# MLP of a hybrid decoder step: weight tiles multiplied as loaded in fp32 instead of split into high and low fp32r parts

## The edit

Every tile is treated as mode F was: TensorE waits for the load and multiplies `raw_c` by `a2_f` or `uT_f` in fp32. The modes, the copies to `hi_c`, the subtractions on GpSimd, and the high and low parts of the tokens are gone. ScalarE writes the turned hidden values straight to `uT_f`. A slot of `raw_c` is loaded again once VectorE has made its two sample operations (as before) and TensorE its products.

```diff
-MODE_UP0, MODE_UP, MODE_DN = "FFPP", "FFPF", "PPPP"
...
-                    if MODES[o] == "F":
-                        sp.wait_ge(mlp_done, o + 1)
-                    else:
-                        sp.wait_ge(m_lo[MODES[o]], parts_by(MODES[o], o))
+                    sp.wait_ge(mlp_done, o + 1)
...
-            for j in PARTS:
-                if j == PARTS[2]:
-                    pool.wait_ge(mix_ready, 1)
-                    pool.wait_ge(out_done, 6 * 16)
-                if MODES[j] == "P":
-                    mlp_low(pool, j)
...
-            act.wait_ge(a2_f_ready, 2)
-            act.activation(a2_hi[:, :], a2_f[:, :], ACT.Copy).then_inc(a2_hi_ready, 1)
...
-                if j + AHEAD in PARTS:
-                    high(j + AHEAD)
...
-                    act.activation(uT_hi[:, HALF * (side % 2):HALF * (side % 2 + 1)], PS[:, 5 + side % 2, :], ACT.Copy).then_inc(uT_hi_ready, 1)
+                    act.activation(uT_f[:, HALF * (side % 2):HALF * (side % 2 + 1)], PS[:, 5 + side % 2, :], ACT.Copy).then_inc(uT_ready, 1)
...
-                    dve.wait_ge(a2_hi_ready, 1)
-                    dve.tensor_tensor(a2_lo[:, :], a2_f[:, :], a2_hi[:, :].bitcast(F32), ALU.subtract).then_inc(a2_lo_ready, 1)
...
-                side = SIDE_AT.get(j - 1)
-                if side is not None:
-                    dve.wait_ge(uT_hi_ready, side + 1)
-                    ss = slice(HALF * (side % 2), HALF * (side % 2 + 1))
-                    dve.tensor_tensor(uT_lo[:, ss], PS[:, 5 + side % 2, :], uT_hi[:, ss].bitcast(F32), ALU.subtract).then_inc(uT_lo_ready, 1)
...
-                if MODES[j] == "F":
-                    mlp_loaded(pe, j)
-                    last = run(raw, a2_f, True, True)
-                else:
-                    hi, lo = hi_c[part(j)], lo_c[part(j)]
-                    x_hi, x_lo = (a2_hi, a2_lo) if up else (uT_hi, uT_lo)
-                    pe.wait_ge(m_hi, PARTS.index(j) + 1)
-                    run(hi, x_lo, True, False)
-                    run(hi, x_hi, False, False)
-                    pe.wait_ge(m_lo[MODES[j]], parts_by(MODES[j], j))
-                    last = run(lo, x_hi, False, True)
+                mlp_loaded(pe, j)
+                last = run(raw, a2_f if up else uT_f, True, True)
```

More of the change, by code:

```diff
@@ L59 @@
 POS = {t: j for j, t in enumerate(STREAM)}
-MODE_UP0, MODE_UP, MODE_DN = "FFPP", "FFPF", "PPPP"
-MODES = [(MODE_DN if t[0] == "dn" else MODE_UP if t[1] else MODE_UP0)[t[2]] for t in STREAM]
-PARTS = [j for j, m in enumerate(MODES) if m != "F"]
-N_RAW, N_PART = 8, 8
+N_RAW = 8
 SIDE_AT = {POS["up", _c + 1, 1] if _c + 1 < NCH else POS["dn", NCH - 2, 1]: _c for _c in range(NCH)}
@@ L139, in splits @@
     return sum(not own(i) for i in range(n + 1))
-def parts_by(mode, j):
-    return MODES[:j + 1].count(mode)
 def hymba_share(nc, xT, xN_d, lnr, prm_d, real, win, wo, wup, wdn, tab_d, cache_k, cache_v, cache_lf, conv_in, ssm_in,
@@ L285, in hymba_share @@
         raw_c = place("raw_c", [P, N_RAW, D], ACT_AT)
[L287 to L290, removed]
         CK_AT = RING_A + 28672
         a2_f, u_f, h_n, junk = (place(t, [P, D], CK_AT + 4096 * i) for i, t in enumerate(("a2_f", "u_f", "h_n", "junk")))
-        a2_hi, a2_lo, uT_hi, uT_lo = (place(t, [P, D], X_AT + 4096 * i, F32R) for i, t in enumerate(("a2_hi", "a2_lo", "uT_hi", "uT_lo")))
+        uT_f = place("uT_f", [P, D], X_AT + 8192)
         u_n, acc_d = (place(t, [P, 2, HALF], X_AT + 16384 + 4096 * i) for i, t in enumerate(("u_n", "acc_d")))
@@ L341, in hymba_share @@
             "wo_done", "wo_sums", "h_ready", "sq2_ready", "sums2_ready", "ss2_made", "std2_ready", "a2_ready"))
-        a2_turned, a2_f_ready, a2_hi_ready, a2_lo_ready = (sem(s) for s in ("a2_turned", "a2_f_ready", "a2_hi_ready", "a2_lo_ready"))
+        a2_turned, a2_f_ready = sem("a2_turned"), sem("a2_f_ready")
         mlp_in = [sem(f"mlp_in{i}") for i in range(N_RAW)]
-        m_hi, m_lo = sem("m_hi"), {"P": sem("m_lo_pool"), "V": sem("m_lo_dve")}
         samp_step, u_sums, us_ready, dn_sums = sem("samp_step"), sem("u_sums"), sem("us_ready"), sem("dn_sums")
-        mlp_done, relu_done, u_ready, u_turned, uT_hi_ready, uT_lo_ready = (sem(s) for s in (
-            "mlp_done", "relu_done", "u_ready", "u_turned", "uT_hi_ready", "uT_lo_ready"))
+        mlp_done, relu_done, u_ready, u_turned, uT_ready = (sem(s) for s in (
+            "mlp_done", "relu_done", "u_ready", "u_turned", "uT_ready"))
         rs2_ready = sem("rs2_ready")
@@ L386, in weight @@
             return raw_a[:, r % 3], hi, lo, raw_in[r % 3], 16 * (r // 3 + 1)
[L388 to L396, removed]
         def mlp_loaded(eng, j):
             eng.wait_ge(mlp_in[j % N_RAW], 16 * (j // N_RAW + 1))
[L401 to L405, removed]
         def wait_used(eng, n):
@@ L945, in _ @@
             act.activation(OQ[:, :, :], OQ[:, :, :], ACT.Exp, scale=-0.5).then_inc(ors_ready, 1)
[L947 to L950, removed]
             def squared(i, f):
@@ L964, in deviations @@
                 act.activation(st2[:, 5:6], PS[:, 7, 48 + i:49 + i], ACT.Sqrt, scale=1.0 / D, bias=eps[:, :]).then_inc(std2_ready, 1)
-            AHEAD = 4
             act.wait_ge(x6_ready, NT)
             act.wait_ge(s_made, NT)
-            for j in PARTS:
-                if j < AHEAD:
-                    high(j)
             act.activation(arow[:, 2, 1:2], eps[:, :], ACT.Sqrt)
@@ L1416, in _ @@
                 mlp_loaded(dve, j)
-                if j + 1 < len(STREAM) and MODES[j + 1] == "V":
-                    mlp_low(dve, j + 1)
                 w = raw_c[:, j % N_RAW, :]
@@ L1794, in side @@
                 if c >= 2:
-                    pe.wait_ge(uT_lo_ready, c - 1)
+                    pe.wait_ge(uT_ready, c - 1)
                 for i in range(PER):
@@ L1806, in _ @@
                 if not up and i == 0:
-                    pe.wait_ge(uT_lo_ready, c + 1)
+                    pe.wait_ge(uT_ready, c + 1)
                 def run(w, x, first, end):
@@ L1820, in _ @@
                     pe.wait_ge(a2_f_ready, 1 + i // 2)
-                    if MODES[j] != "F":
-                        pe.wait_ge(a2_lo_ready, 1)
-                if MODES[j] == "F":
-                    mlp_loaded(pe, j)
-                    last = run(raw, a2_f, True, True)
-                else:
-                    hi, lo = hi_c[part(j)], lo_c[part(j)]
-                    x_hi, x_lo = (a2_hi, a2_lo) if up else (uT_hi, uT_lo)
-                    pe.wait_ge(m_hi, PARTS.index(j) + 1)
-                    run(hi, x_lo, True, False)
-                    run(hi, x_hi, False, False)
-                    pe.wait_ge(m_lo[MODES[j]], parts_by(MODES[j], j))
-                    last = run(lo, x_hi, False, True)
+                mlp_loaded(pe, j)
+                last = run(raw, a2_f if up else uT_f, True, True)
                 last.then_inc(mlp_done, 1)
```

## The program it belongs to

```
h = x + mix @ w_o
u = relu(rmsnorm(h, ln2) @ w_up)        # w_up 1024 x 4096
y = rmsnorm(h + (u * u) @ w_down, ln_f) # w_down 4096 x 1024
```

## Where the time went without the edit

| What | Value |
|---|---|
| Time, median of 3 runs | 656.56 us (653.69 to 656.57) |
| Profiled execution, span of its slowest core (2) | 661.4 us |
| Profiled execution, spans of all cores | 644.4 to 661.4 us |
| PE busy | 526.3 us, 80% of the span |
| DVE busy | 409.5 us, 62% |
| POOL busy | 242.6 us, 37% |
| ACT busy | 238.3 us, 36% |

### One profiled run, no edit

The page is one execution under the profiler, slowest core; times in us unless marked ns, Lnnn a source line. Parts: engine busy times, 40 slices in busy tenths (PEclk is TensorE's granted clock), DMA queues, the critical chain, the costliest instruction groups (busy, mean ns, idle before and its releaser), DMA issues.

```text
span 661.4 us, 7797 instructions; the slowest of 8 cores (644.4 to 661.4 us)
## 1 busy us (share of the span) xinstructions
PE 526.3 (80%) x3000; PEld 451.4 (68%) x3000; DVE 409.5 (62%) x593; ACT 238.3 (36%) x337; POOL 242.6 (37%) x145
## 2 busy tenths in 40 slices
PE   0139986998998999999996995999769657865864
PEld 0039986987998989898986994985446434643554
DVE  0698585556467243535011372237799999999996
ACT  1654426666345633132213211124243224223421
POOL 2135211113200261111107725472075468456751
PEclk9998996999999999999999796599698789777967
DMA  5801100222458541001406535656056546754620
GB/s 133 224 32 33 64 11 22 63 64 65 113 167 263 160 128 33 33 1 67 93 1 208 161 97 160 192 206 254 21 187 211 169 161 203 213 185 150 203 96 32
DMA packets 59294, 80.67 MB, mean 122 GB/s; under 512 B 15964, under 2 KB 43760, under 8 KB 59256
## 3 DMA queue, kind: packets, MB, share of 16 engines
q1 hardware_dynamic: 50904, 72.54, 35.4%
q0 software_dynamic: 1536, 4.21, 2.0%
q10 hardware_dynamic: 6816, 3.41, 1.7%
HBM read 71.19 MB, written 8.96 MB: 121 GB/s over the span
## 4 chain that ended last, share of the span: by engine, by line
DVE 41%; PE 37%; issue 7%; ACT 6%; DMA 6%; another core or an unknown queue 2%; SPq 0%; DVEq 0%; ACTq 0%
DVE acc_u L1371 14%; DVE acc_d L1371 7%; PE PS L1609 6%; PE PS L1610 6%; PE PS L1614 6%; DVE acc L1096 4%; DMA x_all<-xT 3%; DVE x_all L1030 2%; DMA bv_d<-nat 2%; DVE acc_o L1316 2%; DVE acc_u L1369 1%; PE PS L1508 1%; PE PS L1668 1%; PE PS L1692 1%
## 5 line engine op out<-in xcount | busy, mean ns | idle before, releaser
L405 POOL TENSOR_TENSOR lo_c<-raw_c,hi_c 128x1024 fp32r<-128x1024 f32 x41 | 110.3, 2712 | 93.0 <-ACT hi_c L950 93.0
L1609 PE MATMUL PS<-act_hi,hi_a 128*128 128x342 f32 x384 | 127.1, 335 | 0.9 <-ACT hi_a L731 0.9
L1610 PE MATMUL PS<-act_lo,hi_a 128*128 128x342 f32 x384 | 123.1, 325 | 0.0
L416 POOL TENSOR_TENSOR lo_a<-raw_a,hi_a 128x1024 fp32r<-128x1024 f32 x16 | 41.5, 2594 | 213.8 <-ACT hi_a L731 213.8
L1371 DVE SCALAR_TENSOR_TENSOR acc_u<-raw_c,a2s,acc_u 128x512 f32<-128x512 f32 x56 | 96.1, 1717 | 2.8
L1609 PEld LDWEIGHTS PS<-act_hi,hi_a 128*128 128x128 f32 x384 | 74.2, 193 | 2.1 <-issue 2.0
L1610 PEld LDWEIGHTS PS<-act_lo,hi_a 128*128 128x128 f32 x384 | 74.4, 194 | 1.0 <-issue 1.0
L950 ACT ACTIVATE hi_c<-raw_c 128x1024 fp32r<-128x1024 f32 x41 | 42.3, 1053 | 79.3 <-DMA raw_c<-wup 52.3
L1614 PE MATMUL PS<-act_hi,lo_a 128*128 128x342 f32 x384 | 68.5, 321 | 0.0
L1815 PE MATMUL PS<-hi_c,uT_lo 128*128 128x512 f32 x64 | 27.3, 517 | 48.5 <-DVE uT_lo L1436 48.5
L1614 PEld LDWEIGHTS PS<-act_hi,lo_a 128*128 128x128 f32 x384 | 62.3, 190 | 0.0
(11 more groups left out here) (334 smaller groups left out, 1034.7 us busy)
## 6 DMA issues: line engine op xcount, KB each, us to landing
raw_c<-wup SPq DMA_DIRECT2D x32, 512.0 KB, 4.2
raw_c<-wdn SPq DMA_DIRECT2D x32, 512.0 KB, 4.4
raw_a<-win SPq DMA_DIRECT2D x23, 512.0 KB, 4.8
x_all<-xT SPq DMA_DIRECT2D x3, 1368.0 KB, 21.4
wo_t<-wo SPq DMA_DIRECT2D x8, 512.0 KB, 10.4
spare_a<-win SPq DMA_DIRECT2D x6, 512.0 KB, 7.4
kn_d<-nat SPq DMA_DIRECT2D x4, 512.0 KB
kn_g<-kn_d SPq DMA_DIRECT2D x8, 256.0 KB, 5.0
```

The lines of the kernel that those rows point to most:

```text
L405: eng.tensor_tensor(lo_c[i][:, :], raw_c[:, j % N_RAW, :], hi_c[i][:, :].bitcast(F32), ALU.subtract).then_inc(m_lo[mode], 1)
L416: eng.tensor_tensor(lo, raw, hi.bitcast(F32), ALU.subtract).then_inc(w_lo_done, 1)
L1609: pe.matmul(out, hi[:, k, 0:m], act_hi[:, k, cs], start=(k == 0), stop=False)
L1610: pe.matmul(out, hi[:, k, 0:m], act_lo[:, k, cs], start=False, stop=False)
```

## Forecast, written ahead of the run

The prediction took VectorE's sample multiply-adds, stretched by GpSimd's subtractions, as the bound. Savings of 56.1 us in the stage, 5.8 ahead and 1.5 after, 63.4 together, from the 656.56 median gave 593.2 us, range 586 to 608.

## Measured

Faster: a run takes 9.9% less time than it did.

The changed kernel takes **592.55 us** in its profiled execution (span 590.8 us on core 1, the slowest) and 591.75 in another; the kernel before, run on the same chip, has a median of 656.52 (653.69 to 656.57). The ratio is **0.901**, 95% interval 0.896 to 0.906: faster by 64 us. In three of its five runs one or two pairs of cores were granted a mean clock of about 0.91 in place of 0.96 and took some 28 us longer, so that the median of all five, 617.49, is not used here.

The account below looks back on a forecast made before the run.

Parts of the forecast that it names:

- GpSimd's subtractions were paid for on VectorE: MLP stage: VectorE multiply-adds last as long as GpSimd subtractions beside them; without these, 0.76 us each, at most 12.2 per eight tiles.
- The third of the prediction's three payments: MLP stage: TensorE waits for uT_lo behind stretched samples in VectorE's queue, 48.5 us in all; counted within the stage's saving.
- TensorE's sum at full clock: MLP stage: TensorE becomes the bound; 64 tiles x 1.715 us plus column sums, transposes and a small sum make 119.7 us.
- The clock: MLP stage: dense work is granted 0.98 of the clock, against 0.80 before, so the stage takes 122.1 us.
- The loads: MLP stage: 56 later tiles need 2.0 us or 262 GB/s each; this fits with 2% to spare, costing nothing.
- The rival built on that margin: MLP stage: loads become the bound at 229 GB/s; stage 135.8 us, kernel 607; chance 0.10.
- the slots cover the loads: MLP stage: eight raw_c slots leave a load about 12 us from issue to use, against 4.2 us to land.
- The head: Ahead of the MLP stage, from the output projection: first weight product starts near 468.8 instead of 474.56, 5.8 us saved.
- The tail: After the MLP stage: last column sums cost 1.9 us instead of 3.57 straight after dense products; 1.5 us saved.
- The rule of the limiter: MLP stage: current limiter holding dense matmuls at 13/16 clock gives stage 147.3 us, kernel about 618; prediction kept 0.98 instead.
- VectorE slow because of the loads: Rival, MLP stage: something other than GpSimd, such as loads, stretches VectorE's samples; kernel 647 us, chance 0.03.
- Half clock: Rival, MLP stage: TensorE granted 0.50 of the clock throughout; stage 239 us, kernel some 713, slower than before; chance 0.03.

Follow-up runs that it names:

- Experiments 1 and 2: First: kernel before, GpSimd's subtractions cut from 1024 to 64 columns, 580.53 us. Second: changed kernel plus 41 idle GpSimd subtractions that nobody waits for, 654.73 us.
- experiment 3: Changed kernel with VectorE instead of ScalarE writing uT_f, in the queue place where uT_lo stood: 593.19 us, ratio 0.900.
- experiment 4: Changed kernel without the second 512 columns of each up tile's product on TensorE, loads and samples kept: 571.09 us.
- the kernel with sixteen split tiles: Changed kernel with two of a chunk's four up tiles (16 of 64) split again, low parts made by GpSimd: 614.76 us.

## Review

### Why the prediction was right, and where it was not

*GpSimd's subtractions were paid for on VectorE: right.* The multiply-adds took the 0.75 us that the earlier trace rows showed for the time without GpSimd. Experiments 1 and 2 show it from both sides: shortening the subtractions gives more than the whole gain, putting them back idle takes all of it. The third of the prediction's three payments, TensorE's wait for uT_lo, was no cost of its own: it was VectorE's stretched samples as TensorE saw them (experiment 3). The Trainium skill (SBUF — State Buffer, "SBUF: two separate sides") calls the port pair that VectorE and GpSimd share an exclusive lock, held for a whole instruction. The trace agrees in that one engine stands still for the other: each 2.69 us subtraction cost VectorE 1.95 us; but one multiply-add of 0.75 was still done per subtraction, so a block over the whole 2.69 is not shown.

*TensorE's sum at full clock: right, 0.85 us short.* 119.7 was forecast, 120.55 measured. A period of 518.85 - 503.83 = 15.02 us is 32 records of 0.429 and 1.28 for sums and transposes, where 1.20 was put down.

*The clock: a term mis-sized.* "The changed stage is dense, so I take 0.98" gave 122.1 us; the stage was granted 1.00 and took 1.5 us less. The row was a mean over a stretch that is not dense throughout: TensorE was busy for 225.52 of its 240 us. From 250 to 330 us, where the same trace has it busy for all 80 us, it was granted 1.00; from 330 to 370 us, busy for 35.02 of 40, it was granted 0.90.

*The loads: the outcome right, the margin wrong.* "It fits, with 2% to spare in the worse row" took the 267 and 285 GB/s of the earlier trace rows as what fully busy transfer engines move. In experiment 4 they moved 333 at the same share, so the margin was at least some 27%. The share of busy time does not tell the rate. (The share of 0.85 to 0.95 that was to show came out at 0.83.) The rival built on that margin, 607 us at a chance of 0.10, was given too much. The other half of the step, that the slots cover the loads, was right: landing rose only from 4.2 to 4.7 to 5.0 us, no product waited, and four slots would have nearly done.

*The head: 5.8 forecast, 6.4 measured.* The eight samples took 5.39 (5.5 forecast), the column sums 1.84 (1.9), and TensorE kept its clock. *The tail: 1.5 forecast, 1.7 measured,* with the sums again at 1.84.

*The rule of the limiter.* It did not show in this stage: 1.00 on all eight cores at once, each with TensorE fully busy, stages equal to a hundredth. The level does appear, though: in the kernel with sixteen split tiles the granted clock of cores 2 and 3 stood at 0.81, which is 13/16, through the stretch shown. The Trainium skill (TensorE: Matmul & The Clock Gate, "Seeing it yourself") has that level for a whole die under dense work, and by the prediction's estimate from it the kernel would have been at about 618; the trace does not agree, and even in the kernel with sixteen the other six cores, two of them of the same die, were not held at 0.81. What picks the cores and the execution was not found, nor whether a current limit is the cause.

*The other rivals.* VectorE slow because of the loads: no, 752 and 747 ns even at 333 GB/s in experiment 4. Half clock: no.

So the 592.55 lies 0.6 us from the forecast partly by luck, because small errors met: TensorE's sum was 0.85 us too short and its clock took 2.4 us too much; the parts gave 65.7 us in the traces where 63.4 were forecast, while the saving from the median was 64.0.

### What to carry to other kernels

Price work on GpSimd by what it does to VectorE, not by GpSimd's own idle time: here each subtraction took 1.95 us from VectorE, and did so although nobody waited for its result. When a chain runs through a slow engine, ask whether its operations have their usual length, and compare with the same operation at a time when the neighbour is still. A fully busy share of the transfer engines is not a rate: a margin should be read from a stretch that moves the same tiles.

### What was not expected of the hardware

GpSimd's 64-column subtractions show 503 ns each in experiment 1, 19.6 us together, and yet leave VectorE's multiply-adds at 754 and 753 ns (748 and 751 without any): 39 GpSimd operations in the stage, and VectorE loses under 1 us in all. Whether that is because they are shorter than a multiply-add or because they move little data was not separated. Eight cores streamed 512 KB tiles at 330 to 335 GB/s each at once, above the 267 to 305 GB/s that single cores show at a share near 1.00 in the earlier trace rows. And the stage took 120.55 us on every one of the eight cores, so that the differences between their spans, 578.1 to 590.8 us, come from outside it.
